# Halo scores with the queries as weights and the keys as the moving operand

**Profile.** The page is one execution under the profiler, slowest core; times in us unless marked ns, Lnnn a source line. Parts: engine busy times, 40 slices in busy tenths (PEclk is TensorE's granted clock), DMA queues, the critical chain, the costliest instruction groups (busy, mean ns, idle before and its releaser), DMA issues. The chain is left out here.

```text
span 500.5 us, 7803 instructions; the slowest of 8 cores (494.4 to 500.5 us)
## 1 busy us (share of the span) xinstructions
PE 467.1 (93%) x3086; PEld 411.6 (82%) x3086; DVE 284.8 (57%) x497; ACT 238.6 (48%) x406; POOL 45.8 (9%) x24
## 2 busy tenths in 40 slices
PE   2998999989897899999999999999999999999995
PEld 1877778878786678799988687898989999999994
DVE  2792344877777768423245363664322386667665
ACT  4850347666565867414145453535303355444453
POOL 1590001010101300101002020000000000000000
PEclk9999999989899999999999999999999999999999
DMA  8853011422020220304005335285399999999991
GB/s 233 269 175 115 2 44 42 151 64 84 1 84 1 86 83 1 85 1 143 28 0 157 96 111 142 70 203 187 119 287 279 329 314 333 323 318 315 321 312 45
DMA packets 21764, 74.47 MB, mean 149 GB/s; under 512 B 2352, under 2 KB 3776, under 8 KB 21728
## 3 DMA queue, kind: packets, MB, share of 16 engines
q1 hardware_dynamic: 20400, 69.45, 44.1%
q10 hardware_dynamic: 1328, 4.52, 3.7%
HBM read 73.40 MB, written 0.56 MB: 148 GB/s over the span
## 5 line engine op out<-in xcount | busy, mean ns | idle before, releaser
L371 POOL TENSOR_TENSOR ring_l<-raw,ring_h 128x1024 fp32r<-128x1024 f32 x10 | 24.2, 2420 | 236.9 <-ACT ring_h L866 236.9
L420 PE MATMUL project<-x_split,ring_h 128*128 128x512 f32 x112 | 45.8, 409 | 0.0
L422 PE MATMUL project<-x_split,ring_l 128*128 128x512 f32 x112 | 44.0, 393 | 0.0
L421 PE MATMUL project<-x_split,ring_h 128*128 128x512 f32 x112 | 43.9, 392 | 0.0
L383 PE MATMUL project<-own_x_scaled,raw 128*128 128x130 f32 x336 | 40.9, 278 | 0.0
L388 PE MATMUL project<-ring_h,x_split 128*128 128x256 f32 (+1 forms) x128 | 38.7, 302 | 1.8 <-DVE ring_l L1235 0.9
L383 PEld LDWEIGHTS project<-own_x_scaled,raw 128*128 128x128 f32 x336 | 39.8, 194 | 0.1
L383 PEld LDWEIGHTS scores<-token_scale,raw 128*128 128x128 f32 x336 | 39.2, 190 | 0.7
L383 PE MATMUL scores<-token_scale,raw 128*128 128x130 f32 x336 | 39.7, 274 | 0.0
L390 PE MATMUL project<-ring_h,x_split 128*128 128x256 f32 (+1 forms) x128 | 37.7, 295 | 0.0
L389 PE MATMUL project<-ring_l,x_split 128*128 128x256 f32 (+1 forms) x128 | 37.7, 295 | 0.0
(11 more groups left out here) (241 smaller groups left out, 1046.7 us busy)
## 6 DMA issues: line engine op xcount, KB each, us to landing
raw<-in_wall SPq DMA_DIRECT2D x105, 512.0 KB, 6.6
attn_out<-in_wall SPq DMA_DIRECT2D x9, 512.0 KB, 7.7
raw<-in_xt SPq DMA_DIRECT2D x8, 512.0 KB, 6.7
cum<-neg_cum_forget ACTq DMA_DIRECT2D x8, 512.0 KB, 4.7
cum<-in_wall SPq DMA_DIRECT2D x8, 512.0 KB, 7.3
prob<-in_xt SPq DMA_DIRECT2D x1, 520.0 KB, 9.4
out<-attn_out ACTq DMA_DIRECT2D x1, 256.0 KB, 2.4
out<-attn_out SPq DMA_DIRECT2D x1, 256.0 KB, 2.1
```

The lines of the kernel that those rows point to most:

```text
L371: pool.tensor_tensor(lo, raw[RAW[i]], hi.bitcast(F32), ALU.subtract).then_inc(low_g, 1)
L420: pe.matmul(pjb[c], hi[:, kt, :], xh, start=kt == 0, stop=False)
L421: pe.matmul(pjb[c], hi[:, kt, :], xl, start=False, stop=False)
L422: mm = pe.matmul(pjb[c], lo[:, kt, :], xh, start=False, stop=kt == KT - 1)
```

**Old kernel.**

| what | before |
|---|---|
| time, median of 3 runs | 502.31 us (501.96 to 558.73) |
| the profiled execution, span of its slowest core | 500.5 us (cores 494.4 to 500.5) |
| TensorE busy (PE) / weight loads (PEld) | 467.1 us, 93% / 411.6 us, 82% |
| VectorE / ScalarE / GpSimd busy | 284.8 / 238.6 / 45.8 us |
| PE busy, 130 to 165 us | 29.77 of 35 us |
| PE busy, 165 to 185 us | 17.33 of 20 us |
| PE busy, 185 to 230 us | 42.98 of 45 us |
| PE busy, 230 to 290 us | 58.58 of 60 us |
| transfer engines' busy share, 345 to 370 us / 400 to 450 us | 0.60 / 1.00 |

**Computes.**

```python
h = rms_norm(x, g_mix)
proj = h @ w_in                                  # q, k, v of both branches, forget and gate logits
z = einsum("bhqd,bhkd->bhqk", q, k)              # scores, in both branches
y_sb = stick_breaking(z_sb) @ v_sb               # strictly causal, a reverse cumulative sum of log(1 - beta)
y_fx = softmax(z_fx + c[q] - c[k]) @ v_fx        # causal, c is the cumulative log forget gate
mixed = sigmoid(gA) * (y_sb @ w_o_sb) + sigmoid(gB) * (y_fx @ w_o_fx)
x = x + mixed @ w_out
u = causal_depthwise_conv(rms_norm(x, g_ffn) @ w_up, conv_w, conv_b)      # width 3
x = x + (silu(u_gate) * u_val) @ w_down
```

**Change tried.** Before, a halo score was a matmul with 128 keys as weights and the head's two halo queries (high and low, four columns) as the moving operand, 8 per head, into a quarter of a bank. Now the halo queries are the weights: GpSimd copies a pair's halo queries into a tile of zeros at columns 8 apart, and a matmul takes a slice of 128 columns of that tile, shifted by the head and by the half of the keys, with 512 keys moving. All 16 matmuls of a branch accumulate in one bank, whose rows are (half of the keys, high or low, query, head). ScalarE copies the low rows out, VectorE adds high and low into a score tile of 16 x 1024, and the transposes that made that layout before (`halo_turn`) are gone. That bank was one of the two banks of the head values, which now share one, so `values` waits until the head before has been read out. The pick of each head's columns, a matmul with a strided slice of the identity, becomes a transpose of each head's 128 columns. New: `halo_queries` on GpSimd, `halo_lows` on ScalarE, `scores_of` and `halo_picked`.

```diff
+HALO_AT = 72
-        hsum = sb("halo_scores", [P, TB, 2 * H])
+        halo_q = sb("halo_queries", [P, 2, HALO_AT + P], F32R)
-        halo_ps = pv[:, 256:512].rearrange("p (h t s k) -> p h t s k", h=H, t=TB, s=2)
-        values_bank = [pv, tp]
+        values_bank = [pv[:, 0:2 * P], pv[:, 2 * P:4 * P]]
+        halo_ps = tp
+        halo_low = [prob_t[:, 2 * S:2 * S + HALF], norm[:, 0:HALF]]
+        halo_z = [cum_t[0:2 * H, 0:S], sc[FX_HALO % 2][0:2 * H, :]]
+        def scores_of(a):
+            return halo_z[(SB_HALO, FX_HALO).index(a)] if a in (SB_HALO, FX_HALO) else sc[a % 2][:]
+        def halo_picked():
+            return tp[:, 0:H * 33].rearrange("p (m e x) -> p m e x", e=2, x=33)[:, :, :, 0:32:8]
...
 GpSimd
+            pool.memset(halo_q[:].bitcast(F32), 0.0)
+            def halo_queries(p):
+                pool.wait_ge(q_low, 3 if p >= PAIRS else 2 if p == PAIRS - 1 else 1)
+                if p:
+                    pool.wait_ge(halo_scored, p)
+                for e in range(2):
+                    at = halo_q[:, e, HALO_AT:HALO_AT + 64].rearrange("p (s k n) -> p s k n", s=2, n=8)[:, :, 0:HALO, 0]
+                    o = pool.tensor_copy(at, qhl[:, p % PAIRS, e, :, 0:HALO].bitcast(F32))
+                o.then_inc(halo_q_in, 1)
...
 TensorE
             def score_halo(p):
-                if p:
-                    pe.wait_ge(o_sum, 2 * p - 1)
+                pe.wait_ge(halo_q_in, p + 1)
...
-                    for t in range(TB):
-                        mm = pe.matmul(halo_ps[:, h, t, :, :], kk[:, k_slot(a), t * P:(t + 1) * P],
-                                       qhl[:, h // 2, h % 2, :, 0:HALO], start=True, stop=True)
+                    for c in range(2):
+                        at = HALO_AT - 64 * c - h
+                        mm = pe.matmul(halo_ps, halo_q[:, h % 2, at:at + P], kk[:, k_slot(a), HALF * c:HALF * c + HALF],
+                                       start=h == 0 and c == 0, stop=h == H - 1 and c == 1)
             def values(a):
-                if u >= 2:
-                    pe.wait_ge(o_sum, u - 1)
-                if u % H == H - 2:
-                    pe.wait_ge(h_sum, u // H + 1)
+                if u:
+                    pe.wait_ge(o_sum, u)
-            def halo_turn(br):
...
-                for t in range(TB):
-                    mm = pe.transpose(sc[a % 2][0:2 * H, t * P:(t + 1) * P], hsum[:, t, :], ident)
             def halo_pick(br):
-                    mm = pe.matmul(tp[:, 4 * h:4 * h + 4], hq[0:4 * H, P * h:P * h + P], ident[0:4 * H, h:4 * H:H], start=True, stop=True)
+                    mm = pe.transpose(tp[:, 4 * H * h:4 * H * (h + 1)], hq[0:4 * H, P * h:P * h + P], ident[0:4 * H, 0:4 * H])
...
 ScalarE: halo_lows(SB) stands after half_sum of the seventh head, halo_lows(FX) after the weights of the last pair's first head
+            def halo_lows(br):
+                act.wait_ge(halo_scored, PAIRS * (br + 1))
+                if br:
+                    act.wait_ge(k_normed, 2 * PAIRS)
+                for at in (4 * H, 12 * H):
+                    o = act.activation(halo_low[br][at - 4 * H:at - 2 * H, :], halo_ps[at:at + 2 * H, :], ACT.Copy)
+                o.then_inc(h_low, 1)
...
 VectorE: halo_sum(FX) moves from before gate 9 to after head_out of the last pair's first head
             def halo_sum(br):
-                dve.wait_ge(halo_scored, PAIRS * (br + 1))
+                dve.wait_ge(h_low, br + 1)
...
-                for k in range(HALO):
-                    dve.tensor_copy(hsum[:, :, H * k:H * k + H], halo_ps[:, :, :, 0, k].rearrange("p h t -> p t h")).then_inc(h_copied, 1)
-                dve.wait_ge(h_copied, HALO * (br + 1))
-                for k in range(HALO):
-                    d = dve.tensor_tensor(hsum[:, :, H * k:H * k + H], halo_ps[:, :, :, 1, k].rearrange("p h t -> p t h"),
-                                          hsum[:, :, H * k:H * k + H], ALU.add)
+                for c in range(2):
+                    rows = slice(64 * c, 64 * c + 2 * H)
+                    d = dve.tensor_tensor(halo_z[br][:, HALF * c:HALF * c + HALF], halo_ps[rows, :], halo_low[br][rows, :], ALU.add)
                 d.then_inc(h_sum, 1)
```

More of the change, by code:

```diff
@@ L257, in build @@
         half_out, o_sum, o_done = sem("half_out"), sem("o_sum"), sem("o_done")
-        h_copied, h_sum, h_turned, h_masked = sem("h_copied"), sem("h_sum"), sem("h_turned"), sem("h_masked")
+        halo_q_in, h_low, h_sum, h_masked = sem("halo_q_in"), sem("h_low"), sem("h_sum"), sem("h_masked")
         hp_turned, hp_high, hp_low, hpv_done, hq_act, hq_dve, hq_picked, h_half, h_osum, h_odone = (sem(n) for n in (
@@ L369, in _ @@
                     hi, lo = parts(w)
+                    if ORDER[w][0] == "k" and ORDER[w][1] != PAIRS:
+                        halo_queries(ORDER[w][1] - 1)
                     pool.wait_ge(w_high, HIGH_COUNT[i])
                     pool.tensor_tensor(lo, raw[RAW[i]], hi.bitcast(F32), ALU.subtract).then_inc(low_g, 1)
+                    if ORDER[w] in (("k", PAIRS - 1), ("k", 2 * PAIRS - 1)):
+                        halo_queries(ORDER[w][1])
         @block.tensor
@@ L508, in values @@
                     for j in range(4):
-                        mm = pe.matmul(values_bank[u % 2][:, 0:2 * P], v[:, 4 * f + j, u % H, :, :], pt[:, f, j, :, :],
+                        mm = pe.matmul(values_bank[u % 2], v[:, 4 * f + j, u % H, :, :], pt[:, f, j, :, :],
                                        start=f == 0 and j == 0, stop=f == 1 and j == 3)
                     mm.then_inc(pv_used, 1)
-            def halo_turn(br):
[L514 to L519, removed]
-                for t in range(TB):
-                    mm = pe.transpose(sc[a % 2][0:2 * H, t * P:(t + 1) * P], hsum[:, t, :], ident)
-                mm.then_inc(h_turned, 1)
             def halo_weigh(br):
@@ L526, in halo_weigh @@
                 weights_ready(a)
-                pe.wait_ge(o_sum, H * (br + 1))
                 for t in range(TB):
@@ L536, in halo_values @@
                 pe.wait_ge(hp_low, br + 1)
+                pe.wait_ge(o_sum, H * (br + 1))
                 for c, bank in enumerate((tp, pv)):
@@ L668, in _ @@
             keys_norm(PAIRS, 0)
-            keys(PAIRS, 1, range(6, 7))
-            halo_turn(SB)
-            keys(PAIRS, 1, range(7, KT))
+            keys(PAIRS, 1, range(6, KT))
             values(a)
@@ L725, in _ @@
             values(a)
-            halo_turn(FX)
             turn(b)
@@ L944, in sb_exp @@
                         act.wait_ge(turned, 2 * a - 2)
-                act.activation(prob(a)[rows, :], sc[a % 2][rows, :], ACT.Abs).then_inc(absd, 1)
+                act.activation(prob(a)[rows, :], scores_of(a), ACT.Abs).then_inc(absd, 1)
                 act.wait_ge(absd, a + 1)
@@ L996, in half_sum @@
                     act.wait_ge(o_done, u - 1)
-                act.activation(otmp[own, :], values_bank[u % 2][other, 0:2 * P], ACT.Copy).then_inc(half_out, 1)
+                act.activation(otmp[own, :], values_bank[u % 2][other, :], ACT.Copy).then_inc(half_out, 1)
+            def halo_lows(br):
[5 more added lines that the diff above has]
+                o.then_inc(h_low, 1)
             def halo_weights(br):
@@ L1013, in halo_out @@
                     act.wait_ge(h_odone, br)
-                pvh = tp[:, 0:4 * H].rearrange("p (m e c) -> p m e c", e=2, c=4)
+                pvh = halo_picked()
                 act.activation(otmp_h[0:HD, :, :], pvh[HD:P, :, 0, :], ACT.Copy)
@@ L1076, in _ @@
             half_sum(a - 1)
+            halo_lows(SB)
             act.wait_ge(q_scaled, 2 * PAIRS)
@@ L1137, in _ @@
             fx_weights(a)
+            halo_lows(FX)
             turn_out(a)
@@ L1292, in sb_sum @@
                 rows = slice(0, 2 * H if a == SB_HALO else P)
-                pr, s = prob(a)[rows, :], sc[a % 2][rows, :]
+                pr, s = prob(a)[rows, :], scores_of(a)
                 dve.wait_ge(lned, a + 1)
@@ L1302, in sb_log @@
                 dve.wait_ge(scanned, a + 1)
-                dve.tensor_tensor(pr, sc[a % 2][rows, :], pr, ALU.subtract).then_inc(score_free, 1)
+                dve.tensor_tensor(pr, scores_of(a), pr, ALU.subtract).then_inc(score_free, 1)
             def fx_bias(a):
@@ L1318, in fx_bias @@
                 dve.wait_ge(turned, 2 * unit_index(a - 2 if a != SB_HALO + 2 else a - 4) + 2)
-                dve.tensor_tensor_reduce(out=prob(a)[rows, :], in0=sc[a % 2][rows, :], in1=bias[rows, :], scale=-1.0, scalar=3.0e38,
+                dve.tensor_tensor_reduce(out=prob(a)[rows, :], in0=scores_of(a), in1=bias[rows, :], scale=-1.0, scalar=3.0e38,
                                          op0=ALU.add, op1=ALU.min, accum_out=row_max[rows, x:x + 1]).then_inc(score_free, 1)
@@ L1340, in head_out @@
                 dve.wait_ge(half_out, u + 1)
-                dve.tensor_tensor(otmp[own, :], values_bank[u % 2][own, 0:2 * P], otmp[own, :], ALU.add).then_inc(o_sum, 1)
```

(22 more changed lines are left out.)

**After the run.** The kernel now needs 1.4% more time.

The changed kernel takes 1.0137 times as long as the kernel before (95% interval 1.0091 to 1.0184): it is slower by 0.9 to 1.8%. The two runs that this rests on took 506.76 and 512.48 us, against a median of 502.7 us for the kernel before in 18 runs. In the profiled execution, the one of 506.76 us, the slowest core spans 504.6 us, against a span of 500.5 us before.

What follows compares the result with a forecast made beforehand. The prediction took TensorE to set the pace in the attention stretch. Its terms, 6.2 (forgetting) + 4 (stick-breaking) - 1.5 (query norm) - 2 (shared bank), gave 6.7 us less, or 495.6 us, with 489 to 502 us.

Steps and rivals of the forecast that it cites:

- TensorE sets the pace: Attention stretch, about 91 to 345 us: TensorE is busy 85 to 98%, so time taken out should mostly come off the end.
- The last head's wait: Last stick-breaking head: shared values bank makes it wait until its partner is read out after VectorE's halo scan, about 2 us.
- The stick-breaking half: Stick-breaking branch: of 6.2 us saved on TensorE, 4 us counted, since the wait for turned weights depends on VectorE and ScalarE.
- The forgetting half: Forgetting branch: all of about 6.2 us saved should count, TensorE being over 95% busy from 185 us on.
- The sizes on TensorE: TensorE, both branches: halo scores 7.8 us less, old transposes 2.1 us gone, picks 2.5 us less; together 12.4 us.
- Earlier picks: Last pick, ahead of the core's own x in the transfer queue: earlier picks start that stream earlier, before a 9.80 us wait.
- The query norm: Query norm, already 2.0 us late for the halo sums: stands behind two more ScalarE evictions, about 1.5 us worse.
- The way to the other side: Shared values bank delays all 16 heads, 8 more waiting 1.0 us, and stick-breaking savings vanish: about 507.6 us.

**Why the prediction was wrong.**

It said 495.6 us, faster by 6.7 us, with 489 to 502 us; the kernel got slower by about 1.4%. The main cause is one wait: both buffers of the head values came to share a bank, one section of the memory into which TensorE writes, so the eighth stick-breaking head's values had to wait until VectorE had read out the seventh head, and VectorE does that only after the halo's sum, scan and difference. TensorE stands idle 6.04 us there, and the granted clock from 190 to 215 us is 0.86 instead of 1.00. With a bank of its own for that one head the kernel took 502.15 us, 0.999 of the kernel before; with the read-out moved ahead of the halo's work and the bank still shared, 502.34 us; and the shared bank alone, put into the kernel before, took 509.23 us against 502.7 us. Two steps of the prediction failed: the size of this wait, and that TensorE sets the pace in the whole attention stretch, so that its saved time comes off the end. Point by point:

- **The last head's wait, put at about 2 us.** The mechanism was named rightly, the size was not: 12.47 us between two heads' values instead of 5.46 us, 7.0 us, and the lower clock behind it. From the eighth head's values to the first forgetting head's it is 63.95 us on the median core, and 62.56 us with the read-out moved forward; by that the lower clock behind the wait costs about 1.4 us more, an estimate from these two medians. VectorE's part of the wait could have been added up from the timeline before: behind the eighth head's turned weights (the weights transposed for TensorE) VectorE has 1.21 + 2.28 + 1.21 us of halo work and 1.39 us of key split before it gets to the read-out of 0.4 us. In the changed kernel TensorE runs out of other work 0.8 us after those weights (at 191.84 us, the weights end at 191.05 us). The Trainium skill's page "Perfetto Trace Analysis" (Optimizing Tensor Performance, Matmuls) says that independent matmul groups should rotate through different PSUM banks, so that the read-out of one overlaps the matmuls of the next; the trace agrees in this one place, with 6.04 us, and the run with the other order shows that the rotation is not needed where the read-out comes early enough. Why two engines must be kept apart in a bank at all stands in the Trainium skill's page "PSUM — Partial Sum Buffer" (PSUM bank collisions raise a hardware error): accesses of two engines to one bank and quadrant at once raise an error. No run here let them meet.

- **The stick-breaking half of TensorE's saved time, counted as 4 of 6.2 us.** On the median core nothing of it came: from the first to the seventh head's values it is 76.2 us before and after. This was the step that failed in its direction: "TensorE sets the pace" in the whole attention stretch. In the second and third stick-breaking pair the round of ScalarE and VectorE sets it; from the first head's scores to its values it is 18.27 us in every kernel tried, and TensorE's saved time lengthens the wait ahead of the values, from 2.33 to 3.21 us in the third pair. In the last pair some of it did come, 20.0 to 20.4 us from the sixth to the seventh head's values instead of 21.9 us or more, and the clock took it back: on the three cores of the changed kernel that kept 1.00 up to there it is 73.1 us from the first to the seventh head's values (74.9 to 75.0 us before, at 1.00), on the five others 75.9 to 76.9 us. With three of the four groups of halo scores left out altogether the kernel before got slower, 1.006 times, and its granted clock between 91 and 180 us fell to 0.90 to 0.94. With the idle time filled by matmuls that add zeros, the changed kernel with the repaired wait went from 0.999 to 0.9921 of the kernel before (502.15 us, and 498.71 us on another chip), and the clock there was 1.00. What TensorE did before the clock fell was to wait, 3.2 us in the third pair (4.0 us with the scores left out); with the wait filled it is 0.84 us. The Trainium skill's page "TensorE: Matmul & The Clock Gate" (What's actually happening) says that the clock goes by how busy TensorE has been recently; the traces agree, 0.92 against 1.00 in the same stretch.

- **The forgetting half, 6.2 us, all to count.** About a fifth of it came. From the first head's scores to the seventh head's values it is 117.7 us before and 115.6 us after on the median core, 2.1 us less (115.7 us with the last stick-breaking head repaired, 117.0 us with the waits filled as well, so this gain is not firm). Then 1.5 us are lost: from the seventh to the eighth head's values it is 6.43 us instead of 4.89 us, in every run of the changed kernel. There VectorE's new halo sum stands ahead of the eighth head's turned weights, and TensorE waits for those. VectorE's sum, TensorE's wait after it, and the same values in the kernel before:

```profile
341.45 1.39 DVE L1372 TENSOR_TENSOR scores<-turn_and_values,norm 16x512 f32<-16x512 f32 x2
```

```profile
345.46 1.31 PE L531 MATMUL turn_and_values<-prob_turned,v_split 128*128 128x256 f32 x8 [1.97 <-DVE prob_turned L1351]
```

```profile
339.92 1.31 PE L509 MATMUL turn_and_values<-prob_turned,v_split 128*128 128x256 f32 x8 [0.15 <-DVE prob_turned L1333]
```

The old sum took 0.73 us, in two pairs of operations of 0.35 us, and stood ahead of the seventh head's turned weights; that the 1.5 us come from the sum's place is read from the order in the trace, no run moved it. Around this wait, too, the clock falls on some cores: from 335 to 352 us it is 0.90 on four of the changed kernel's eight, and 1.00 on all eight before; no run filled this wait. From there to the end 0.6 us are gained, less than the cores differ in it (156.1 to 161.6 us), together 1.2 us.

- **The sizes on TensorE, 12.4 us less.** The picks came as put (1.3 us, said 1.4 us, though 16 times its 81 ns are 1.3 us) and the transposes went. The halo scores were to fall from 15.2 to 7.4 us, but these are two measures. The 15.2 us add up the groups' own durations, with the end of each group's last matmul, which overlaps the next group; the 7.4 us go by the time until the next group starts. By the first measure they fell to 9.2 us. By the second a group of sixteen took 1.76 us (165.06 to 166.82 us) and a group of four now takes 0.98 us (167.03 to 168.01 us), 245 ns a matmul where 231 ns were put: over the eight groups 14.1 us and 7.8 us. So about 6 us went, not 7.8 us.

- **Earlier picks were to start the weights earlier, behind which a 9.80 us wait stood.** That reading was wrong: the 9.80 us are a transfer on the chain, and TensorE works on under it. It is busy 24.44 of the 25 us from 345 to 370 us in the kernel before and waits 0.6 and 0.7 us for these weights. And the picks came later in the changed kernel, not earlier.

- **The query norm, put at 1.5 us worse** for two more copies on ScalarE ahead of its halo sums. It waits 1.9 us where it waited 2.0 us: the sums came about 1 us later on the cores shown, and so did TensorE (at 173.68 us instead of 172.66 us). This term was not needed. (In this branch the copies stand behind the read-out of the sixth head, not of the seventh as the description of the change has it.)

- **The way to the other side, 507.6 us,** was named as the shared bank delaying all 16 heads. It was one head, for longer, and 6.0 us there with the lower clock did what sixteen waits of 1 us were to do; that the figure lies near the measured 506.76 and 512.48 us is luck. With 7 us for this wait in place of 2 us and nothing for the stick-breaking half the prediction's own sum is 6.2 - 1.5 - 7, or 2.3 us slower, outside its range.

**What to carry to other kernels.**

Before counting time taken from an engine, take the interval between two of its fixed points in each stretch and ask which engines' work fills it: where another engine's round sets it, the saving becomes idle time. On TensorE idle time can cost more than nothing, because the clock falls behind it; work that changes nothing, put into the wait, was worth 0.7% here (0.9921 against 0.999 of the kernel before). When two buffers are merged into one bank, walk through the reader's order at each handover, and move the read-out ahead of long work that does not need it.

**What was not expected of the hardware.**

A kernel with less work on TensorE was slower (505.62 us against 502.7 us, with three of the four groups of stick-breaking halo scores left out), and one with some 6 us of added work that changes nothing was faster (0.9921 against 0.999 of the kernel before). In both, the granted clock between 91 and 180 us moved the way that the idle time would have it: 0.90 to 0.94 with the scores left out, 0.94 to 1.00 before, 1.00 with the wait filled. The cores of one execution differ in it: with the last head's wait repaired and the others not filled, all eight cores waited 3.2 to 3.3 us ahead of the first head's values and 2.7 to 3.2 us ahead of the third and fifth head's, and the clock fell on six of them and stayed at 1.00 on two. One of these two ended at 489.9 us with a mean clock of 1.000, the slowest core at 499.6 us with 0.976, and the time is that of the slowest. Not all of this difference is the clock: with the waits filled and the clock at 1.00 in that stretch on every core the cores still ended between 492.2 and 499.0 us.
